# The rotation table of blocks 2 and 3: what GpSimd waits for before it builds it

### What does this kernel compute?

```python
cq, ckv, kr, u, gl = jnp.split(h @ p["w_in"], IN_SPLITS, axis=-1)
k_c, v_c = mla_kv(cckv, ckr, p, None, None)      # context tokens
q_l = mla_q(cq, p, cos, sin)                     # 8 heads, q and k each with an RMS norm
k_l, v_l = mla_kv(ckv, kr, p, cos, sin)
a_l = latent_attention(q_l, k_l, v_l, k_c, v_c) @ p["w_o_attn"]

def s5_states(u, p, init_f, init_b):             # one pass forward, one backward
    lam_bar = jnp.exp(lam * dt)
    b_bar = ((lam_bar - 1.0) / lam)[..., None] * bmat
    bu = jnp.einsum("gnc,bsgc->bsgn", b_bar, ug)
    _, xs = lax.associative_scan(_ssm_combine, (a, bu), reverse=reverse, axis=1)
y = y + jnp.einsum("gcn,bsgn->bsgc", cm, xs).real   # read-out, for both directions
x = x + g1 * merge_branches(a_l, s_l, gl, p["w_out"])
x = x + g2 * conv_ffn(modulate(rmsnorm(x, p["norm2_g"]), sh2, sc2), p)
```

### Which lines change?

One line of POOL's queue. Before the table of blocks 2 and 3, POOL waited until DVE had raised `cpD_ready` to 2, that is until the C table of block 1 and then that of block 0 were complete. Now it waits until DVE has raised `k_ready`, the last instruction of the key norm. The waits for the two weight panels stay. What stands in each engine's queue, and in which order, is the same in both kernels.

```diff
@@ -717,7 +717,7 @@
             tt(r1, tq[:, 0], tq[:, 1], ALU.subtract).then_inc(q_ready, 1)
             tt(r2, tq[:, 2], tq[:, 3], ALU.add).then_inc(q_ready, 1)

-            pool.wait_ge(cpD_ready, 2)
+            pool.wait_ge(k_ready, 1)
             used(pool, last_of(RING_MID, N_LATE))
             used(pool, last_of(RING_MID + 1, N_LATE))
             e_table(1)
```

### Where does the old version spend its time?

The page is one execution under the profiler, slowest core; times in us unless marked ns, Lnnn a source line. Parts: engine busy times, 40 slices in busy tenths (PEclk is TensorE's granted clock), DMA queues, the critical chain, the costliest instruction groups (busy, mean ns, idle before and its releaser), DMA issues.

```text
span 436.6 us, 6787 instructions; the slowest of 8 cores (427.3 to 436.6 us)
## 1 busy us (share of the span) xinstructions
PE 371.3 (85%) x2491; PEld 244.3 (56%) x2491; DVE 309.0 (71%) x724; ACT 168.8 (39%) x378; POOL 110.0 (25%) x164
## 2 busy tenths in 40 slices
PE   5058799999979999989878664699897999999995
PEld 1036477544444456656667453544365788888731
DVE  6779299999986679957479898983226466666411
ACT  3566130330014541175678130213133656666310
POOL 1199000000000033089999994001000000000000
PEclk9999689999999999999999695889998999999999
DMA  7999999677886384240013350499999999999300
GB/s 214 314 357 286 343 351 287 239 233 238 276 263 205 120 299 183 95 124 23 2 26 79 115 157 2 137 321 330 349 338 341 340 339 333 336 339 352 158 2 24
DMA packets 22836, 96.81 MB, mean 222 GB/s; under 512 B 3569, under 2 KB 9553, under 8 KB 12820
## 3 DMA queue, kind: packets, MB, share of 16 engines
q1 hardware_dynamic: 21860, 94.68, 66.0%
q10 hardware_dynamic: 944, 1.70, 1.0%
HBM read 94.05 MB, written 2.33 MB: 221 GB/s over the span
## 4 chain that ended last, share of the span: by engine, by line
PE 55%; DVE 25%; SPq 7%; DMA 7%; issue 4%; ACT 2%; DVEq 0%; ACTq 0%
PE ps L1582 37%; DVE ring L1171 8%; DMA ring<-in_panels 7%; SPq L496 6%; PE ps L1970 4%; PE ps L1810 3%; DVE BP L1065 2%; PE ps L1760 2%; DVE W L1462 2%; DVE SBD L1065 2%; PE ps L1951 2%; DVE W L1065 2%; PE ps L1751 1%; DVE tmpA L1065 1%; DVE btmp L1065 1%
## 5 line engine op out<-in xcount | busy, mean ns | idle before, releaser
L1073 DVE SCALAR_TENSOR_TENSOR cv<-ps,VEC,cv 128x64 f32<-128x64 f32 x88 | 23.0, 282 | 32.4 <-ACT cv L1036 30.8
L1582 PE MATMUL ps<-ring,h2T 128*67 128x256 f32 x176 | 42.4, 384 | 0.3 <-DVE ring_lo L475 0.3
L1582 PE MATMUL ps<-ring,xnT 128*128 128x512 f32 x96 | 41.5, 592 | 0.0
L1171 DVE SCALAR_TENSOR_TENSOR ring<-ring,c_row 128x1024 f32<-128x1024 f32 x32 | 38.8, 1224 | 1.2 <-DMA ring<-in_panels 0.3
L1582 PE MATMUL ps<-ring,hoT 128*66 128x256 f32 (+1 forms) x160 | 33.4, 369 | 2.0 <-DMA ring<-in_panels 2.0
L1582 PE MATMUL ps<-up_hi,h2T_hi 128*67 128x256 f32 x88 | 29.0, 330 | 2.9 <-DVE ring_lo L475 2.9
L559 POOL TENSOR_TENSOR qsb<-qsb,qst 66x768 f32<-66x768 f32 x1 | 1.5, 1466 | 116.5 <-DVE qst L1073 116.5
L1582 PEld LDWEIGHTS ps<-ring,xnT 128*128 128x128 f32 x96 | 18.2, 190 | 22.1 <-issue 22.0
L1582 PEld LDWEIGHTS ps<-ring,hoT 128*66 128x66 f32 x160 | 21.9, 138 | 14.0 <-issue 3.2
L1582 PEld LDWEIGHTS ps<-ring,h2T 128*67 128x67 f32 x176 | 23.3, 142 | 11.0 <-issue 0.6
L1810 PE MATMUL ps<-CP,SBD 128*10 128x128 f32 x256 | 13.6, 382 | 17.6 <-DVE SBD L1065 17.6
(11 more groups left out here) (280 smaller groups left out, 818.3 us busy)
## 6 DMA issues: line engine op xcount, KB each, us to landing
ring<-in_panels SPq DMA_DIRECT2D x78, 1024.0 KB, 17.6
xall<-in_x SPq DMA_DIRECT2D x1, 2048.0 KB, 13.5
TTm<-kf_scratch SPq DMA_DIRECT2D x32, 64.0 KB, 2.7
u_scratch<-ust ACTq DMA_DIRECT2D x6, 256.0 KB, 6.3
ring<-in_panels SPq DMA_DIRECT2D x2, 768.0 KB, 11.5
ustage<-u_scratch SPq DMA_DIRECT2D x8, 192.0 KB, 3.5
ring<-in_panels SPq DMA_DIRECT2D x2, 576.0 KB, 16.7
xall<-in_ctx SPq DMA_DIRECT2D x1, 1024.0 KB, 17.8
```

Of the source, the lines that this page charges most:

```text
L1073: return V_.scalar_tensor_tensor(out=o_, in0=x_, scalar=s, in1=y_, op0=op0, op1=op1)
L1171: ins = V_.scalar_tensor_tensor(out=w[:, i, :] if last else vjunk[:, :], in0=w[:, i, :], scalar=1.0, in1=c_[:, :], op0=ALU.mult, op1=ALU.m ...
L1582: ins = pe.matmul(out_, w_, x_, start=(first and i == 0), stop=(last and i == len(wx) - 1))
```

### How long did it take before?

| | us |
|---|---|
| median of 3 executions | 437.55 (437.03 to 439.36) |
| profiled execution, its own time | 438.46 |
| span of its slowest core (core 5) | 436.6 |
| spans of all cores | 427.3 to 436.6 |
| busy on core 5: PE, DVE, ACT, POOL | 371.3, 309.0, 168.8, 110.0 |

### What did the forecast say?

It took the chain to run through DVE, slowed by turns with POOL in the SSM, then PE. Lead of 3.0 us times 0.81 gives 2.4; median 437.55 less 2.4 gives 435.1 us, range 433.0 to 438.0.

### Faster or slower?

Faster: a run takes 0.5% less time than it did.

| | before | after |
|---|---|---|
| median of 9 executions each, on one chip, us | 437.55 (436.34 to 439.36) | 435.49 (434.12 to 436.61) |
| ratio | | 0.995, 95% interval 0.9928 to 0.9971 |
| the same two on a second chip (17 and 12 executions) | 436.18 | 433.94; ratio 0.9947, 0.9930 to 0.9964 |
| profiled execution, its longest span | 438.46, 436.6 (core 5) | 435.01, 433.2 (core 2) |

The change makes the kernel 0.5% faster: 2.1 us on the first chip (1.3 to 3.2 by the interval), 2.2 on the second. The forecast was 2.4.

A forecast was written before the change was run, and what follows sets the result against it.

The forecast's parts named there:

- mechanism A: Main case: POOL's lead removes DVE's waits for its turn in block 1; 2.4 us gained, 435.1 us; chance 0.72.
- POOL starts at the key norm's end: C table: POOL opens 9.6 us sooner, twelve instructions beside DVE's twelve, third level a quarter us behind DVE's end.
- D: Rival: POOL is not held up in the C table and keeps 9.6 us of lead; about -7.5, 430; chance 0.06.
- E: Rival: the change does nothing because another wait of POOL ends last; chance no more than rounding.
- What DVE loses there: C table: DVE loses 0.3 us beside twelve short POOL instructions; near bounds 0 and 0.4, far bound 2.9.
- The lead, 3.0 us: POOL against the chain after the C table: 3.3 us ahead less DVE's delay of 0.3.
- The slack of 0.3 us before the key turns: Before PE's third head of key turns: a DVE delay up to 0.3 us costs the chain nothing.
- The rate, 0.81: End of block 1: each us of POOL's time costs DVE 0.81 us; 7.2 us lost during 8.9.
- Block 0: collisions move, their number stays: Block 0 of the states: POOL busy throughout, number of collisions about the same; one more or less is 1.2 us.
- The gain arrives at the end of the kernel: From the SSM's end on, PE has no long weight waits, so a shift arrives one for one.
- B: Rival: DVE pays short POOL instructions in full, C table 2.9 us late; 437.7, no change; chance 0.14.
- C: Rival: as B, and TensorE's clock falls in the key turns' wait; +2.6 us, 440.2, slower; chance 0.06.

The follow-up runs named there:

- early start: Kernel after, with POOL's wait on the key norm removed altogether ahead of the table; 430.15 us, ratio 0.9845 to the kernel before.
- six long ones: Kernel after, with six POOL products of 128x512 added ahead of the rotation table, into a free scratch tile; 440.5 us, ratio 1.0072 to the kernel before.
- second row of after: The unedited kernel after, run on a second chip; 433.94 us, ratio 0.9947 to the kernel before.
- half a B table after block 1: Kernel after, with half of block 3's B table held for block 1's states, gate diagonal for block 2's; 428.66 us, ratio 0.982 to before.

### Why was the prediction right, and where its steps were off?

The time came out as forecast (435.49 against 435.1) and by the mechanism A, but several of its terms were off. The lead was 0.4 larger than forecast, and block 1 opened 0.4 later, which the forecast had at nothing; these two offset each other, and that the sum came so close (2.5 to 2.7 us at the opening of block 2, 2.1 and 2.2 measured, 2.4 forecast) is in part luck.

- **POOL starts at the key norm's end; one POOL instruction per DVE instruction; third level a quarter us behind DVE.** Held: 174.60, twelve up to 183.49, 0.18 behind. Rivals D (no hold-up) and E (no effect) are out.
- **What DVE loses there: 0.3 us, bounds 0 and 0.4.** Mis-sized; it measured 0.00. The rows of the stretch at 37 us are below. The first two groups of three DVE instructions took 2.11 us each, the third, which met the copy of 256 columns, 2.19, and three alone 2.05: 0.26 in all, of which at most 0.14 goes to the copy. The loss lies on `btmp<-E,zp`, 0.73 to 0.75 long instead of 0.69, which starts 0.61 behind an `E<-E,zp` of 0.69, so before that one has ended; and on the last `E<-E,btmp`, 0.77. In the C table each DVE instruction starts 0.03 after the one ahead has ended, and the loss is nothing. That the gap hides it, as the prediction argued for a part, fits both, but no run varies the gap alone.
- **The lead, 3.0 us.** It was 3.4: 3.61 less 0.18, with no delay of DVE to take off.
- **The slack of 0.3 us before the key turns.** Wrong, and without effect here, since there was no delay. The early start passed all of its 1.5 us on to PE, the six long ones all of their 4.9. The prediction counted two heads from 184.5; the earlier trace rows give 184.33 plus two heads, 1.46, so 185.79, and the copy ended at 185.64. In the early start PE goes on 0.14 behind the end of that copy, so nothing is left.
- **The rate, 0.81.** Between `W<-W` of block 1 and block 2 the gain was 2.8 us, 0.81 of 3.43. Pulling the tail in further keeps it: the early start stands another 5.7 us ahead in the C table (9.17 less 3.45) and takes 4.5 us out of blocks 0 and 1 (24.6 plus 20.4 in the second row of after, against 23.6 plus 16.9), 0.8 per us. It is 0.9 for the last instruction (1.7 us of path for 1.90), and 0.3 or less when POOL falls back by 3.1 us. What it stands for is a count of collisions, and it ends where the tail leaves the block.
- **Block 0: collisions move, their number stays.** Block 1 opened 0.4 us later, inside the allowance of one collision. Less this, the 3.0 between blocks 1 and 2 are the 2.6 us at the opening of block 2; what separates these from the 2.1 and 2.2 measured is within the intervals.
- **The gain arrives at the end of the kernel.** Held: PE's waits before the outputs of blocks 0 and 2 moved by 0.3 at most, that of block 1 by 3.0, and from the last states to the end of the span it is 143.5 us before and 143.2 after.
- **B, DVE pays the short ones in full, and C, the clock falls in the wait.** B is refuted by 0.76 beside all twelve, and C with it: the granted clock from the key turns to 224 us was 1.00 before and after. The mechanism of both is real: with instructions of 512 columns DVE does pay, PE does stand, and behind 4.85 us of standing the clock does fall. Only the size of POOL's instructions kept this change clear of it.

The timeline of DVE in the kernel before, for the second point; it goes with the earlier trace rows.

```profile
38.14 0.73 DVE L1065 TENSOR_TENSOR btmp<-E,zp 128x512 f32<-128x512 f32 x1
...
43.14 0.77 DVE L1065 TENSOR_TENSOR E<-E,btmp 128x512 f32<-128x512 f32 x1
...
44.55 0.69 DVE L1065 TENSOR_TENSOR btmp<-E,zp 128x512 f32<-128x512 f32 x1
```

The rule weighed there, of the Trainium skill ("SBUF — State Buffer", "SBUF: two separate sides"), has one side hold the shared pair for the whole instruction. The rows agree on who meets whom: readers of PSUM pay nothing, and the turns are strict. On the length the measurement decides: in the C table DVE's loss beside a POOL instruction of 0.23 to 0.30, 0.40, 0.45, 0.62 and 1.10 us (its own time when alone) was 0, 0.09, 0.14, 0.30 and 0.78. That is POOL's reported time less about 0.3, and never below nothing. It is no rule for other places: a DVE instruction of 0.19 lost 1.70 beside the diagonal (1.90 alone), and ahead of the norm's end small ones did cost. The Trainium skill, "Perfetto Trace Analysis", section "GPSIMD Engine Instruction", says that such a reported time runs on until the last write is acknowledged; that would be a reason for a part of the 0.3, and no run here shows it.

### What carries over to other kernels?

When two engines take turns, cost a POOL instruction by what the DVE instruction beside it grows by, at that size: small ones can be free beside one chain of DVE instructions and not beside another, and large ones cost nearly their whole time. Ask first where the queue's tail falls, for an earlier start pays only in the stretch that the tail leaves. And rather than only start a long POOL queue earlier, cut it into pieces that fit the stretches in which DVE reads PSUM: here one line earlier gave 2 us, and the waits that placed the pieces, with the earlier start, gave 9.6.

### What did the runs show of the hardware?

- The cost of a turn depends on POOL's columns with a floor: 0 up to 64 columns, 0.09 for a product of 128 (0.14 for a sum), 0.30 at 256, 0.78 at 512, all beside DVE instructions of 128x576 that are 0.76 us long and each wait for the one before. Why 0.3 us are free is open. Beside DVE's steps ahead of the key norm's end the floor is not there: twelve instructions of 16 and 32 columns and the first two of 64 cost 0.6 us in all.
- DVE's scan takes turns as well: two of them take 3.41 us alone (block 2 before) and 5.23 beside POOL's B table (block 1, before and after).
- POOL's reported times hold its wait for the turn: a product of 128x64, 0.30 us alone, is given with 3.29 us beside a DVE instruction of 3.43 (169.57 in the early start).
- TensorE's granted clock stayed at 1.00 behind 1.50 us of standing and was 0.77 in the six us behind 4.85 us of it, 0.50 over 190 to 192 and 1.00 again from 193; the 36 matmuls there took 5.90 instead of 4.36 us. Behind 6.08 us of standing it was 0.50 for the next five (half a B table after block 1).
- A delay of DVE in front of block 0 can vanish in its wait for POOL: 0.8 us late at block 0, not late at block 1 (the two rows of after).
